# A hybrid attention and short-conv block on eight cores: conv groups placed over attention blocks 0 to 30, the conv product kept in its input buffer, a quarter of the output weights over K and V of the first kv head

## The edit

The conv groups get a list, `CONV`, that says which group stands in which slot, and a count of slots for each block: four in blocks 0 to 3, three in blocks 4 to 29, two in block 30, none in block 31. The filler of a block has `NSEG` segments of eight halves, spread evenly over the 16 steps. The chain of the conv (three taps, in buffer Y before) now runs in the 512-column buffer TC, and the product is written over U shifted by one column; Y is gone. V is laid out with the kv head outermost, and four of the 16 chunks of the output weights go to K and V of kv head 0 from block 17 on; the other twelve go to three blocks of HN at blocks 29, 30 and 31. The halo of CC and that of CX are computed apart.

```diff
-CBLK = 24
+N1 = 32
+CONV = [(4 * j + kind, b) for j in range(7) for kind in (CC, CX, CB, GC) for b in range(4)]
+CONV += [(28 + kind, b) for kind in (CC, CX) for b in range(4)]
+CONV += [(30, 0), (30, 1), (31, 0), (30, 2), (31, 1), (30, 3), (31, 2), (31, 3)]
+NSLOT = [4] * 4 + [3] * 26 + [2, 0]
+SLOT0 = [N1 + sum(NSLOT[:k]) for k in range(NBLK + 1)]
+NSEG = [NSLOT[k] + (2 if k + 1 < NBLK else 0) for k in range(NBLK)]
+def seg_bank(k, seg):
+    return 6 + (SEG0[k] + seg) % 2
...
-    V1 = sb("V1", [128, NKT, 2, 130], BF16)
+    V1 = sb("V1", [128, 2, NKT, 130], BF16)
-    Y = flat_f32(MIX[:, 6:8, :])
-    WOUT = [HN[:, r, :, :].rearrange("p a b -> p (a b)").rearrange("p (e d) -> p e d", e=4) for r in range(NQB)]
+    WOUT = [KT[:, 0, 0:D], KT[:, 0, D:2 * D], V0[:, 0:D], V0[:, D:2 * D]]
+    for r in range(3):
+        hn_blk = HN[:, r, :, :].rearrange("p a b -> p (a b)")
+        WOUT += [hn_blk[:, i * D:(i + 1) * D] for i in range(4)]
...
+            def fill(k, seg, half):          # TensorE
+                n0 = SLOT0[k]
+                bank, other = seg_bank(k, seg), seg_bank(k, seg + 1)
+                if seg == 0:
+                    if half == 0:
+                        wait_conv_read(pe, n0 - 2)
...
+                    if half == 4 and k > 0:
+                        wait_conv_read(pe, n0 - 1)
+                        o_transposes(k - 1, other)
+                    q_project(k + 1, bank, half)
+                elif seg == 1:
+                    if half == 0:
+                        if k > 0:
+                            pe.wait_ge(v_ma, k)
...
+                    conv_project(n0, range(2 * half, 2 * half + 2))
+                elif seg == 2:
+                    if half == 0:
+                        pe.wait_ge(v_qn, NPAIR + k + 2)
+                    gate_project(k + 1, bank, half)
+                elif seg == 3:
...
+                    if half == 4:
+                        pe.wait_ge(v_gate, k + 2)
+                        q_transposes(k + 1, other)
+                    conv_project(n0 + 1, range(2 * half, 2 * half + 2))
+                elif seg == 4:
...
+                    conv_project(n0 + 2, range(2 * half, 2 * half + 2))
+                else:
...
+                    conv_project(n0 + 3, range(2 * half, 2 * half + 2))
...
-                    if k < CBLK:
-                        n0 = 32 + 4 * k
-                        for hq in range(3 * s, 3 * s + 3):
-                            seg, half = divmod(hq, 8)
...
+                    for hq in range(NSEG[k] * 8 * s // NST, NSEG[k] * 8 * (s + 1) // NST):
+                        fill(k, *divmod(hq, 8))
...
+            def after_seg(k, seg):           # ScalarE
+                return -(-(seg + 1) * NST // max(NSEG[k], 1))
...
-                        if s == 4:
-                            q_squares(k + 1, 6)
-                        if s == 7:
-                            conv_evict(n0)
-                        if s == 9:
-                            gate_tanh(k + 1, 6)
...
+                    if s == after_seg(k, 0) and k + 1 < NBLK:
+                        q_squares(k + 1, seg_bank(k, 0))
+                    if s == after_seg(k, 1) and k + 1 < NBLK:
+                        conv_evict(n0)
+                    if s == after_seg(k, 2) and k + 1 < NBLK:
+                        gate_tanh(k + 1, seg_bank(k, 2))
+                    if s == after_seg(k, 3) and NSLOT[k] >= 3:
+                        conv_evict(n0 + 1)
...
-                    ch(dve.tensor_scalar(out=yb, in0=U[:, u0:u0 + 512], scalar1=CONVW[:, 3 * j + 1:3 * j + 2],
+                    ch(dve.tensor_scalar(out=TC, in0=U[:, u0:u0 + 512], scalar1=CONVW[:, 3 * j + 1:3 * j + 2],
...
-                    dve.tensor_tensor(out=yb, in0=PS[:, bank, :], in1=yb, op=ALU.mult).then_inc(v_cb, 1)
+                    dve.tensor_tensor(out=zb, in0=PS[:, bank, :], in1=TC, op=ALU.mult).then_inc(v_cb, 1)
...
-                if 9 + k < 32:               # GpSimd
-                    load_conv(9 + k)
+                for wi in range(9, 32):
+                    if k == (slot_block(CONV_AT[(wi - 2, 3)]) + 1 if CONV_AT[(wi - 2, 3)] >= N1 else 0):
+                        load_conv(wi)
...
-                if k >= NBLK - NQB - 1 and k + 1 < NBLK:
-                    r = (k + 1) % NQB
-                    pool.wait_ge(s_ga, k + 2)
+                if k == 17:
+                    pool.wait_ge(s_pv, 16 * NST)
                     for i in range(4):
-                        pool.dma_start(out=WOUT[r][:, i, :], in_=wout_d[4 * r + i]).then_inc(d_wo[r], 16)
+                        pool.dma_start(out=WOUT[i], in_=wout_d[i]).then_inc(d_wo[0], 16)
+                if k >= NBLK - 3:
+                    r = k - (NBLK - 3)
+                    pool.wait_ge(s_ga, min(k + 1, NBLK))
+                    wait_conv_done(pool, CONV_AT[(31, r)])
+                    for i in range(4):
+                        pool.dma_start(out=WOUT[4 * (r + 1) + i], in_=wout_d[4 * (r + 1) + i]).then_inc(d_wo[r + 1], 16)
```

More of the change, by code:

```diff
@@ L41, in pair_ending, with slot_block, count_before @@
     return LAST_F.index(f) if f in LAST_F else None
+N1 = 32
+CONV = [(4 * j + kind, b) for j in range(7) for kind in (CC, CX, CB, GC) for b in range(4)]
+CONV += [(28 + kind, b) for kind in (CC, CX) for b in range(4)]
+CONV += [(30, 0), (30, 1), (31, 0), (30, 2), (31, 1), (30, 3), (31, 2), (31, 3)]
+CONV_AT = {slot: n for n, slot in enumerate(CONV)}
+NCONV = len(CONV)
+NSLOT = [4] * 4 + [3] * 26 + [2, 0]
+SLOT0 = [N1 + sum(NSLOT[:k]) for k in range(NBLK + 1)]
+NSEG = [NSLOT[k] + (2 if k + 1 < NBLK else 0) for k in range(NBLK)]
+SEG0 = [sum(NSEG[:k]) for k in range(NBLK + 1)]
+def seg_bank(k, seg):
+    return 6 + (SEG0[k] + seg) % 2
+def slot_block(n):
+    return [k for k in range(NBLK) if SLOT0[k] <= n < SLOT0[k + 1]][0]
 def conv_bank(n):
-    if n < 32:
+    if n < N1:
         return 6 + n % 2
-    return 6 if n % 4 == 2 else 7
+    k = slot_block(n)
+    i = n - SLOT0[k]
+    return seg_bank(k, 1 if i == 0 else i + 2)
+HALO_IN = {}
+for _n in range(N1, NCONV):
+    _k, _wi = slot_block(_n), CONV[_n][0]
+    if _n - SLOT0[_k] == 2 and _wi % 4 in (CC, CX) and _wi not in HALO_IN.values():
+        HALO_IN[_k] = _wi
+def count_before(n, kind):
+    return len([1 for wi, b in CONV[:n] if wi % 4 == kind])
 def build_program():
@@ L178, in build_program @@
         s_conv = [sem("pe_cc"), sem("pe_cx"), sem("pe_cb"), sem("pe_gc")]
-        s_halo = sem("pe_halo")
+        s_hcc = sem("pe_halo_cc")
+        s_hcx = sem("pe_halo_cx")
         s_q = sem("pe_q")
@@ L228, in wait_conv_read, with wait_halo_read @@
         def wait_conv_read(eng, n):
-            wi, b = divmod(n, 4)
+            wi, b = CONV[n]
             j, kind = divmod(wi, 4)
             eng.wait_ge(conv_read[kind], 4 * j + b + 1)
+        def wait_halo_read(eng, wi):
+            eng.wait_ge(a_uh if wi % 4 == CC else v_halo, wi // 4 + 1)
         def wait_conv_done(eng, n):
-            wi, b = divmod(n, 4)
+            wi, b = CONV[n]
             j, kind = divmod(wi, 4)
@@ L282, in _ @@
                 load_tabq(k)
[L283 to L287, removed]
             sp.wait_ge(s_ga, NBLK)
             load_xo(1)
+            sp.wait_ge(s_conv[GC], 32)
+            load_xo(0)
+            sp.wait_ge(v_mc, 32)
+            sp.dma_start(out=GFIN, in_=gfin_d).then_inc(d_gfin, 16)
             sp.wait_ge(v_og, NBLK)
@@ L347, in q_transposes, with o_transposes @@
                 ins.then_inc(s_qt, 1)
-            def o_transposes(k):
+            def o_transposes(k, bank):
                 pe.wait_ge(v_og, k + 1)
-                psb = PS[:, 7, :].bitcast(BF16)
+                psb = PS[:, bank, :].bitcast(BF16)
                 for i in range(4):
@@ L387, in conv_project, with conv_halo @@
                     ins.then_inc(s_conv[kind], 1)
[L389 to L394, removed]
+            def conv_halo(wi, bank, col):
+                for kc in range(KC):
+                    ins = pe.matmul(out=PS[:, bank, col:col + 2], lhsT=WC[wi % 2][:, kc, :],
+                                    rhs=HH[:, kc, :], start=(kc == 0), stop=(kc == KC - 1))
+                ins.then_inc(s_hcc if wi % 4 == CC else s_hcx, 1)
             def scores(e):
@@ L418, in values @@
                         ins = pe.matmul(out=PS[:, 4 + qt // 2, (qt % 2) * 256:(qt % 2) * 256 + 129],
-                                        lhsT=PT[e % 3][:, i, qt * 128:(qt + 1) * 128], rhs=V1[:, kt, h // 4, 0:129],
+                                        lhsT=PT[e % 3][:, i, qt * 128:(qt + 1) * 128], rhs=V1[:, h // 4, kt, 0:129],
                                         start=(kt == 0 and qt % 2 == 0), stop=(kt == NKT - 1), skip_group_check=True)
                 ins.then_inc(s_pv, 1)
+            def fill(k, seg, half):
[4 more added lines that the diff above has]
+                        wait_conv_read(pe, n0 - 2)
+                        if k - 1 in HALO_IN and NSLOT[k - 1] == 3:
```

(145 more changed lines are left out.)

8 lines of the change are left out of this document (4 added, 4 removed).

## The program it belongs to

```python
hn = rmsnorm(x, norm_in)                                # x (4, 4096, 2048) f32
q, k, v, g_attn, cb, cc, cx, g_conv = split(hn @ w_in)  # w_in (2048, 6656)
q, k = rope(rmsnorm(q)) * 128**-0.5, rope(rmsnorm(k))   # per head of 128
attn = softmax(q @ k.T) @ v * silu(g_attn)              # not causal
u = cc * cx                                             # (B, S, 1024)
y = conv_b + w0 * u[t-1] + w1 * u[t] + w2 * u[t+1]
conv = cb * y * silu(g_conv)
out = rmsnorm(x + concat([attn, conv]) @ w_out, norm_final)
```

## The kernel as it stood

| what | before |
|---|---|
| median of 3 runs (lowest, highest) | 1736.95 us (1735.04, 1737.27) |
| the profiled execution's own time | 1737.43 us |
| its span on the slowest core (core 3) | 1735.9 us |
| spans of the other cores | 1717.9 to 1730.3 us |
| TensorE busy | 1584.6 us, 91% |
| ScalarE busy | 808.9 us, 47% |
| VectorE busy | 581.4 us, 33% |
| mean granted clock of TensorE, core 3 | 0.963 |

### One profiled run, no edit

How to read it: one execution, slowest core, us unless ns; L and a number is a source line. 1 busy time by engine, 2 the same in 40 slices (tenths; PEclk the granted TensorE clock), 3 DMA queues, 4 the chain that set the end, 5 groups by cost and what they waited for, 6 DMA issues and landing times.

```text
span 1735.9 us, 35493 instructions; the slowest of 8 cores (1717.9 to 1735.9 us)
## 1 busy us (share of the span) xinstructions
PE 1584.6 (91%) x13904; PEld 983.2 (57%) x13904; DVE 581.4 (33%) x1176; ACT 808.9 (47%) x1164; POOL 118.5 (7%) x172
## 2 busy tenths in 40 slices
PE   1888999999999999999999999999998888899997
PEld 1444445466666666666666666666666666444443
DVE  2665365631332242133224213222422222133333
ACT  2554334245555545555554554555456676411111
POOL 2111011100000000000000000000000010000000
PEclk9877899999999999999999999999999899999998
DMA  8643233220301021030103103001210143433342
GB/s 210 189 143 131 89 112 109 49 39 7 56 19 20 20 49 32 7 56 19 20 19 56 26 8 56 19 20 20 44 62 8 38 92 68 98 146 146 146 164 103
DMA packets 41430, 117.83 MB, mean 68 GB/s; under 512 B 3378, under 2 KB 24114, under 8 KB 32818
## 3 DMA queue, kind: packets, MB, share of 16 engines
q1 hardware_dynamic: 31332, 79.86, 13.3%
q0 software_dynamic: 9936, 35.69, 11.8%
HBM read 134.45 MB, written 16.78 MB: 87 GB/s over the span
## 4 chain that ended last, share of the span: by engine, by line
PE 77%; DVE 8%; issue 6%; ACT 5%; POOL 2%; DMA 2%; DVEq 0%; ACTq 0%; SPq 0%; POOLq 0%
PE PS L384 22%; PE PS L566 13%; PE PS L359 13%; PE PS L418 12%; PE PS L405 11%; PE PS L331 4%; POOL SMALL L981 2%; DVE QN L764 2%; ACT JNK L601 2%; PE PS L311 2%; DMA WQA<-x_own 2%; ACT PG L686 1%; DVE MIX L744 1%; ACT MIX L584 1%; DVE OGQ L829 1%
## 5 line engine op out<-in xcount | busy, mean ns | idle before, releaser
L686 ACT ACTIVATE PG<-PS,SMALL 128x1024 bf16<-128x1024 f32 x512 | 568.9, 1116 | 501.0 <-PE PS L405 499.3
L384 PE MATMUL PS<-HN,WR 128*128 128x512 bf16 x2048 | 497.7, 385 | 2.1 <-issue 2.1
L384 PEld LDWEIGHTS PS<-HN,WR 128*128 128x128 bf16 x2048 | 199.4, 99 | 235.7 <-issue 29.3
L418 PE MATMUL PS<-V,PG 128*128 128x129 bf16 x4096 | 319.6, 221 | 14.5 <-ACT PG L686 9.2
L418 PEld LDWEIGHTS PS<-V,PG 128*128 128x128 bf16 x4096 | 266.3, 98 | 98.8 <-issue 34.6
L359 PE MATMUL PS<-WQA,HN 128*128 128x128 bf16 x4096 | 275.8, 221 | 43.3 <-DVE QN L764 41.2
L359 PEld LDWEIGHTS PS<-WQA,HN 128*128 128x128 bf16 x4096 | 251.8, 99 | 108.4 <-issue 65.2
L566 PE MATMUL PS<-HN,MIX 128*128 128x512 bf16 x1024 | 221.3, 379 | 0.0
L566 PEld LDWEIGHTS PS<-HN,MIX 128*128 128x128 bf16 x1024 | 100.1, 98 | 120.3
L405 PE MATMUL PS<-QT,KT 128*128 128x512 bf16 x512 | 155.1, 385 | 2.7 <-DVE QT L811 2.7
L405 PE MATMUL PS<-OGQ,KT 128*128 128x512 bf16 x512 | 153.2, 381 | 0.0
(11 more groups left out here) (93 smaller groups left out, 1011.9 us busy)
## 6 DMA issues: line engine op xcount, KB each, us to landing
WR<-wcv POOLq DMA_DIRECT2D x32, 512.0 KB, 6.2
MIX<-x_own SPq DMA_DIRECT2D x11, 1024.0 KB, 5.0
WQA<-x_own SPq DMA_DIRECT2D x10, 1024.0 KB, 4.9
MIX<-x_oth SPq DMA_DIRECT2D x10, 1024.0 KB, 4.9
TAB<-tabk SPq DMA_DIRECT2D x32, 256.0 KB, 3.7
HN<-wout POOLq DMA_DIRECT2D x16, 512.0 KB, 10.5
WQA<-x_oth SPq DMA_DIRECT2D x6, 1024.0 KB, 4.9
WR<-x_own SPq DMA_DIRECT2D x6, 1024.0 KB, 5.0
```

The costliest lines, as they stand in the source:

```text
L384: ins = pe.matmul(out=PS[:, conv_bank(n), :], lhsT=WC[wi % 2][:, kc, :], rhs=HN[:, b, kc, :], start=(kc == 0), stop=(kc == KC - 1))
L418: ins = pe.matmul(out=PS[:, 4 + qt // 2, (qt % 2) * 256:(qt % 2) * 256 + 129], lhsT=PT[e % 3][:, i, qt * 128:(qt + 1) * 128], rhs=V1[:, kt ...
L686: act.activation(out=PT[e % 3], in_=PS[:, 2 * (e % 2):2 * (e % 2) + 2, :], func=AF.Exp, bias=NEGB, scale=1.0).then_inc(a_ex, 1)
```

## On the chip

The kernel now needs 3.8% less time.

The changed kernel takes 1670.49 us (median of 4 runs, 1660.24 to 1677.84); the kernel before, with its runs beside these, 1736.95 us (median of 3 runs, 1735.04 to 1737.27). The ratio is 0.9616, 95% interval 0.9545 to 0.9688: 67 us less, where 37 were forecast. The profiled execution took 1677.84 us, its span on the slowest core (core 0) is 1676.3 us. In some executions (one of 1824.48 us among those of the kernel before) the cores of one die have a lower granted clock and take longer; these are in no median or ratio here, and block lengths are read from a core of an undisturbed die, which is named.

What follows compares the result with a forecast made beforehand. TensorE was taken to bound the kernel where the change acts. Refilling 31.5 us, plus 21 for vanished q norm waits, less 13 for new waits, about 39 off 1737, gave 1698, stated as 1700 us; range 1688 to 1717.

Steps and rivals of the forecast that it cites:

- Refilling the bare blocks: Blocks 24 to 30, without conv: moved conv groups fill steps with too little matmul work, returning 7 x 4.5 = 31.5 us.
- The yardstick: A four-group block's 38.0 us less 13.8 us of conv gives 24.2 us for an equally dense block without conv.
- The wait for the q norm in the conv blocks: Gate projection's wait, 0.9 us each, expected to vanish in 26 blocks of three conv groups: 21 us less.
- The wait for the normalised output in the first step of a three-group block: Two pieces of filler instead of three there, so waits of 0.5 us each: 13 us more.
- A three-group block: Blocks 4 to 29: one conv group fewer, 38.0 - 3.46 = 34.5 us, before the two added wait terms.
- Block 30 with two groups: Block 30, given two conv groups by the change, was put at about 31 us.
- The conv product in its input buffer and the last output weights: VectorE's work count stays unchanged; weights issued in blocks 30 and 31 should land before the output projection.
- too little matmul work: Bare blocks' 4.5 us excess: steps where TensorE waits for the exponential, the q norm and the normalised output.
- The forecast's rival: Tighter waits cost TensorE 1.5 us in each of 27 blocks, 8 us before output projection: 1748 us; slower 0.05.

## Review

### Why the prediction was wrong

The direction was right, the size was not: 1700 us with a range of 1688 to 1717 us, measured 1670.49.

The main cause of the measured outcome: TensorE's stalls behind late work of other engines are gone from all attention blocks, and the wait of the gate projection for the q norm is the largest of them (41.1 us in 31 blocks before, none after, on core 6). With the long ones in the bare blocks went their dips of the granted clock. Two things in the change took the stalls out. In the blocks with conv groups it is that ScalarE does its small services (squares of q, tanh of the gate, emptying of conv banks) in the step right after the filler that they serve is done; before, it did them one step later. With the services alone put one step earlier the kernel before took 0.9783 of its time; with the squares and the tanh put back one step in the changed kernel only 0.6% of its 3.8% was left. In the bare blocks it is the moved conv groups, but they aren't what it takes: with every conv group left in blocks 0 to 23, the services one step earlier there and the filler of the bare blocks laid out evenly, the kernel took 0.9636 of its time before, the changed kernel 0.9616, with overlapping intervals. The attention stretch was 1024.9 us in both (core 0 of the one, core 6 of the other).

Point by point:

- Refilling the bare blocks was to return 4.5 us in each of seven, 31.5 us. The yardstick was a block with four conv groups, 38.0 us, less its conv work: 24.2 us. That yardstick was itself stalled. The changed kernel's blocks of four groups, with the same matmuls, take 36.5 us in the mean, so a dense bare block would be 22.7 us and the excess on core 3, which the forecast read, 6.0 us, 42 us in all.
- The wait for the q norm in the conv blocks was priced at 0.9 us, from the wait list, counted for 26 blocks, 21 us in all, and said to vanish because a block of three groups spreads the same conv group over more steps. **This is the step that failed**, in its size and in its reason. Size: the stalls cost TensorE 1.5 us in the mean block (38.0 to 36.5): 1.06 us at the gate projection, read from start to start, and 0.36 at the transposes of q, which were left out. As the stalled block was the yardstick of all, the 1.5 us leave all of blocks 1 to 30, so with the refilling kept at 31.5 us the term is 45 us and not 21 (or, with the refilling at 42 us, 1.5 us in the 23 conv blocks; the sum is the same). Reason: spreading doesn't take the wait away, the earlier service does. With the services alone one step earlier and all blocks at four groups, the conv blocks fell by 1.4 us; with the conv groups spread and the squares and the tanh one step later, the wait was back at 0.87 us in each of 30 blocks.
- The sum 31.5 + 45 - 13 gives 63.5 us. On core 3 the attention stretch fell from 1095.5 to 1024.9 us, by 70.6. Most of the 7 us above the sum is that a three-group block waits less for conv evictions than a four-group one (1.6 us in the changed kernel's three blocks of four groups, 7.5 us in the 26 of three): it takes 33.3 us, where 36.5 - 3.46 + 0.5 is 33.5, 26 times.
- The wait for the normalised output in the first step of a three-group block was priced at 0.5 us each, 13 us in all. It measured 14.7 us in 28 blocks, so the mechanism and the size are right, the size in part by luck: of the 4.1 us in 8 waits that gave the price, 1.7 us are one wait in block 31, and the seven in bare blocks are 0.34 us each. (Of the 20.5 us in 8 waits for the q norm that the forecast gave to the bare blocks, one wait is the last conv block's; its sum doesn't use this.)
- A three-group block was reckoned at 34.5 - 0.9 + 0.5 = 34.1 us, and measured 33.3. Its usual length, 32.8 us, is the sum to the tenth once it starts from the usual block of four groups without the stalls: 35.8 - 3.46 + 0.5. The Trainium skill, TensorE: Matmul & The Clock Gate, Part 1 ("Wait — 56ns, not 53.3ns?"), gives 215.7 ns between the starts of matmuls of 512 columns at the full clock; the trace agrees, 1.73 us for eight, 216 ns.
- Block 30 with two groups, reckoned at about 31 us, took 29.8, as it has no stall either.
- The conv product in its input buffer and the last output weights were said to cost nothing. The stretch behind the blocks is 233.4 us in both kernels on core 0. What they cost within the blocks wasn't tried apart: the wait list of the changed kernel's attention stretch on core 6 has no wait for a transfer, and its waits for conv evictions are 9.2 us against 9.9 before.
- The reason given for the bare blocks, "too little matmul work", was half the truth. With the filler spread evenly and the gate projection in another PSUM bank than q they took 23.6 to 24.0 us instead of 27.0 to 29.7, with no work added. What little work does is to leave TensorE exposed to the wait: in a bare block it was 2.8 us, in a conv block 0.9.
- Dips of the clock weren't in the sum. On the kernel before, core 3, the granted clock was 0.93 from 1280 to 1430 us, and the bare blocks took 28.7 us in the mean, where those of core 6 that ran at 1.00 took 27.0 to 27.3. With the filler of the bare blocks laid out evenly it was 1.00 there. So 1.4 to 1.7 us of the mean bare block's excess on that core was clock, which fell after the long waits (the last section has one).

The forecast's rival, tighter waits on one shared conv buffer and late weights that make the kernel slower, didn't appear: VectorE's conv evictions hold TensorE for 9.2 us in 8 waits after, 9.9 in 6 before.

### What to carry to other kernels

A block used as a yardstick for "dense" has to be checked for stalls first: add up its matmuls at their start-to-start spacing, and where the sum is short of the block, find the difference before using it. Where a chain of small steps over three engines (squares on ScalarE, power on GpSimd, norm on VectorE) has to be done before the next filler may have its PSUM bank, the place of its first step in ScalarE's order can be worth as much as the balance of the work: here one step of sixteen took 2% off the kernel before and put 3% on the changed one. Before moving work to fill a thin stage, spread the filler that it has and take the wait out of it; here that, with the earlier services, brought the same time with far less change.

### What the runs showed of the hardware

In one bare block the granted clock fell during a wait of 2.79 us, though matmuls had run up to it at full clock. The kernel before, core 6, TensorE's timeline in block 28:

```profile
1386.90 0.59 PE L405 MATMUL PS<-QT,KT 128*128 128x512 bf16 x2
1390.29 1.01 PE L359 MATMUL PS<-WQA,HN 128*128 128x128 bf16 x8 [2.79 <-DVE QN L764]
1391.10 1.07 PE L418 MATMUL PS<-V,PG 128*128 128x129 bf16 x8
```

and the busy time and granted clock of the stretches around it (stretch, its length, busy us and count of PE, PEld, DVE, ACT, POOL, then the granted clock, DMA share, GB/s):

```profile
1370.00:1386.00 16.00, 14.76 (x194) 11.47 (x194) 2.76 (x8) 11.10 (x11) 2.18 (x4) 1.00 0.69 133
1386.00:1389.00 3.00, 1.05 (x10) 0.58 (x10) 0.27 (x2) 3.00 (x11) 1.04 (x1) 1.00 0.01 1
1389.00:1392.00 3.00, 1.71 (x16) 1.74 (x18) 2.90 (x10) 0.35 (x1) 0.00 (x0) 0.51 0.00 0
1392.00:1395.00 3.00, 2.78 (x21) 2.17 (x21) 0.23 (x1) 1.11 (x1) 0.00 (x0) 0.50 0.38 87
1395.00:1398.00 3.00, 3.00 (x36) 2.44 (x36) 0.00 (x0) 1.84 (x2) 0.00 (x0) 0.86 0.00 0
```

The granted clock fell from 1.00 to 0.5 (1.2 GHz) towards the end of the wait and stayed there for 6 to 7 us; eight value matmuls took 1.07 us instead of 0.62. The same wait didn't do so in every bare block: in blocks 24 to 27 of this core the waits were 2.75 to 2.85 us and the clock stayed at 1.00, and they took 27.0 to 27.3 us where block 28 took 29.7. Why it fell in one and not in another, no run here shows. The Trainium skill, TensorE: Matmul & The Clock Gate, Part 1 ("What's actually happening"), says that the clock is set by how busy the array has been, with 1.2 and 2.4 GHz as the two states; these rows agree. The shorter waits of the conv blocks (0.9 us for the q norm, at most 1.7 us for a conv eviction) didn't cost the clock: its mean was 1.00 from 370 to 1250 us on this core.
